# Attention output norm of a hybrid decoder layer: factor applied at PSUM emptying, sums behind the first recurrence scores

## The chip, the cores and the metric

The kernel runs on one core of one Trainium2 chip. The metric is the device time in microseconds (us) of one execution; three executions of the kernel before gave a median of 2974.84 us (2974.32 to 2976.3). The core has a matrix engine (PE, with its weight loads listed as PEld), a vector engine (DVE), an activation engine (ACT), a general engine (POOL) and a queue engine (SP) that only issues transfers here. Engines run their own instruction lists in order and meet at semaphores.

## The reference, cut to what matters

One decoder layer, 320 tokens (256 of a prompt, 64 of eight running sequences): a SwiGLU block, a mixer, a second SwiGLU block. The mixer's output is what the change touches:

```
def mixer_out(o_att, o_hg, og, attn_gain, hg_gain, w_out, dtype):
    a = rms_norm(o_att.reshape(B, T, ATT_WIDTH), attn_gain)          # over all 1024 columns
    h = rms_norm(o_hg, hg_gain).reshape(B, T, HG_WIDTH) * silu(og)   # over 128 columns a head
    return jnp.concatenate([a, h], axis=-1) @ w_out                  # 2048 x 2048
```

`o_att` is the result of three attention branches. `o_hg` is that of a gated linear recurrence (HGRN2) with eight heads, evaluated in chunks of 64 tokens. Since `rms_norm` divides a token's row by one number (the root of the mean of its squares), that division can be done before or after the product with `w_out`; the gain belongs to the columns of `o_att` and has to come before.

## The kernel before, in words

Everything lies with channels on the 128 partitions and the 320 tokens along the row. A matrix product of full precision is made from three products of rounded halves: a tile's high part (`xh`, `whi`/`ohi`, written by ACT as a rounding copy) and its rest (`xl`, `wlo`/`olo`, written by DVE as a difference). The attention output sits in `q2` (eight tiles of 128x320, `mixed(0)` to `mixed(7)`), the recurrence's output in `proj` (`mixed(8)` to `mixed(15)`).

The kernel runs the first SwiGLU block, then the input projection with the attention beside it (`pe_in`, `act_in`, `dve_in`), then the mixer's end (`mix_pe`, `mix_act`, `mix_dve`, lines 1971 to 2078), then the second SwiGLU block. The mixer's end begins when the last attention output is copied to `q2` (semaphore `s_o`). The order on each engine is written out by hand:

- Attention norm. ACT squares the eight tiles into two buffers (`act_att_squares`, L1687), PE sums the squares over partitions with a matrix of ones into `bank[7]` (`pe_att_sums`, L1695), ACT takes the root (L1689), DVE the reciprocal (`dve_att_scale`, L1700) and scales the eight tiles in place (L1703). Then ACT writes `xh` (`act_mixed_hi`, L1708) and DVE `xl` (`dve_mixed_lo`, L1712).
- Recurrence of chunk c. DVE forms differences of decays (`dve_decays`, L1827 to L1831), ACT takes their exponentials (`act_decays`, `act_carried`, L1794 to L1803), DVE multiplies them by keys and queries (`dve_decayed`, L1845 to L1850), PE makes the scores (`pe_hgrn_scores`, L1759) and turns the keys (L1766), DVE masks the scores (`dve_masked`, L1862), ACT copies the turned keys (`act_keys`, L1813), PE makes the results (`pe_hgrn_results`, L1779, L1781, and L1786 into banks 6 and 7), DVE takes them (`dve_results`).
- Output projection. It is cut into 32 half tiles: number i from 0 to 15 multiplies the attention half of `w_out` (rows 0 to 1023), 16 to 31 the recurrence half. For each, ACT and DVE split the weights (`act_out` L1721, `dve_out` L1725), PE makes 24 matmuls (`pe_out`, L1744 to L1746), DVE adds the result to `xt` (`dve_out_evict`, L1733).

These are interleaved in 20 beats b. Even beats 0 to 8 hold the scores of chunk b/2, odd beats its results; from beat 10 on there is one head of the eight short sequences a beat (`pe_head`, `dve_head`), and from beat 12 on a head's norm. `OUT_AT` says which half tile a beat makes: half tile b in beat b up to 10, then 11, 12, 13, 14, 15 in beats 12, 14, 17, 18, 19. ACT prepares the weights of half tile 1 (`act_out(1)`) and the exponentials of chunk 1 (`act_decays(1)`) at the start of its beat 0, and the turned keys of chunk 0 (`act_keys(0)`) behind them. `pe_hgrn_results(0)` waits for the masked scores and for these keys, and before L1786 for `o_rt`, since `bank[7]` has to be read first.

Of the kernel before, what the change touches and what calls it, by code (L numbers as in the profile page):

```python
# [13 lines left out]
F32 = mybir.dt.float32  # L14
F32R = mybir.dt.float32r
I32 = mybir.dt.int32
ALU = mybir.AluOpType
# [3 lines left out]
P = 128  # L21
D = 2048
KT = D // P
# [63 lines left out]
def build(nc, io, scr):  # L87
    ctx = ExitStack()
    with ctx:
# [3 lines left out]
        def at(name, off, shape, dt=F32):  # L93
            n = 4
            for d in shape[1:]:
                n *= d
            assert off * KB + n <= 207.8 * KB, (name, off, n)
            return nc.alloc_sbuf_tensor_at(name, shape, dt, offset=BASE + -(-int(off * KB) // 32) * 32)
# [131 lines left out]
        am = at("am", 14.125, [P, HG, 64])  # L230
        dk_ = at("dk", 46.125, [P, 2, HG * 160])
        ks_ = at("ks", 66.125, [P, 2, HG, 64])
        osq = at("osq", 70.125, [P, 2, T])
        ort = at("ort", 72.625, [P, T])
        vt = at("vt", 92.125, [P, 3, HG * P])
        kst = at("kst", 104.125, [P, HG * P])
        vm_ = at("vm", 140.125, [64, 2, NB, P])
# [1442 lines left out]
        def mixed(x):  # L1680
            return q2[:, x // 4, x % 4, :] if x < 8 else proj[:, T_HI + x - 8, :]

        def act_att_squares(act):
            for x in range(8):
                if x >= 2:
                    act.wait_ge(s["o_ss"], x - 1)
                act.activation(osq[:, x % 2, :], mixed(x), ACT.Square).then_inc(s["o_sq"], 1)  # L1687
            act.wait_ge(s["o_ss"], 8)
            act.activation(ort[:, :], bank[7][:, 0:T], ACT.Sqrt, scale=1.0 / 1024, bias=eps_c[:, 0:1]  # L1689
                           ).then_inc(s["o_rt"], 1)  # L1690

        def pe_att_sums(pe):
            for x in range(8):
                pe.wait_ge(s["o_sq"], x + 1)
                pe.matmul(bank[7][:, 0:T], ones[:, :], osq[:, x % 2, :], start=x == 0, stop=x == 7  # L1695
                          ).then_inc(s["o_ss"], 1)

        def dve_att_scale(dve):
            dve.wait_ge(s["o_rt"], 1)
            dve.reciprocal(ors[:, :], ort[:, :]).then_inc(s["o_rs"], 1)  # L1700
            dve.wait_ge(s["o_rs"], 1)
            for x in range(8):
                dve.scalar_tensor_tensor(out=mixed(x), in0=mixed(x), scalar=gain_att[:, x:x + 1],  # L1703
                                         in1=ors[:, :], op0=ALU.mult, op1=ALU.mult).then_inc(s["o_ap"], 1)

        def act_mixed_hi(act, x):
            act.wait_ge(s["o_ap"], x + 1)
            act.activation(xh[:, x, :], mixed(x), ACT.Copy).then_inc(s["x_hi"], 1)  # L1708

        def dve_mixed_lo(dve, x):  # L1710
            dve.wait_ge(s["x_hi"], x + 1)
            dve.tensor_tensor(xl[:, x, :], mixed(x), xh[:, x, :].bitcast(F32), ALU.subtract).then_inc(s["x_lo"], 1)  # L1712


        def act_out(act, i):
# [9 lines left out]
            dve.tensor_tensor(olo[:, i % 2, :], oraw[:, out_buffer(i), :], ohi[:, i % 2, :].bitcast(F32), ALU.subtract  # L1725
                              ).then_inc(s["o_lo"], 1)

        def dve_out_evict(dve, i):
            m = i % KT
            dve.wait_ge(s["o_done"], i + 1)  # L1730
            if i == 0:
                dve.wait_ge(s["xt_ld"], 16)
            dve.tensor_tensor(xt[:, m, :], xt[:, m, :], bank[i % 2][:, 0:T], ALU.add).then_inc(s["o_ev"], 1)  # L1733

        def pe_out(pe, i):
            pe.wait_ge(s["o_lo"], i + 1)
            if i >= 2:
                pe.wait_ge(s["o_ev"], i - 1)
            for k in range(8):
                x = 8 * (i // KT) + k  # L1740
                if i % KT == 0:
                    pe.wait_ge(s["x_lo"], x + 1)
                c = slice(k * P, (k + 1) * P)
                pe.matmul(bank[i % 2][:, 0:T], ohi[:, i % 2, c], xh[:, x, :], start=k == 0, stop=False)  # L1744
                pe.matmul(bank[i % 2][:, 0:T], ohi[:, i % 2, c], xl[:, x, :], start=False, stop=False)  # L1745
                mm = pe.matmul(bank[i % 2][:, 0:T], olo[:, i % 2, c], xh[:, x, :], start=False, stop=k == 7)  # L1746
            mm.then_inc(s["o_done"], 1)
# [223 lines left out]
        def mix_pe(pe):  # L1971
            pe_in(pe)
            pe.wait_ge(s["ev"], EV_IN)
            pe.wait_ge(s["s_o"], 4 * NB + 1)
            pe_att_sums(pe)
            pe.wait_ge(s["hv_eva"], 3)
            pe.wait_ge(s["hv_evd"], 3)
            for b in range(BEATS):
                if b < 2 * (NC + 1):
                    if b % 2 == 0:  # L1980
                        pe_hgrn_scores(pe, b // 2)
                    elif b // 2 < NC:
                        pe_hgrn_results(pe, b // 2)
                elif b - 10 < HG:
                    pe_head(pe, b - 10)
                if b >= 12:
                    pe_head_sum(pe, b - 12)
                if b in OUT_AT:
                    pe_out(pe, OUT_AT[b])
            for i in range(KT, N_OUT):  # L1990
                pe_out(pe, i)

        def mix_act(act):
            act_in(act)
            act_out(act, 0)
            act.wait_ge(s["s_o"], 4 * NB + 1)
            act_att_squares(act)
            act.wait_ge(s["h_cum"], HG)
            act_decays(act, 0)
            act_carried(act, 0)  # L2000
            for x in range(8):
                act_mixed_hi(act, x)
            for b in range(BEATS + 1):
                if b in OUT_AT:
                    act_out(act, OUT_AT[b] + 1)
                if b < 2 * (NC + 1):
                    if b % 2 == 0:
                        if b // 2 < NC:
                            act_decays(act, b // 2 + 1)
                        act_keys(act, b // 2)  # L2010
                    elif b // 2 < NC:
                        act_carried(act, b // 2 + 1)
                    else:
                        act.activation(flat(proj[:, T_HG:T_HG + HG, :]), flat(proj[:, T_HG:T_HG + HG, :]), ACT.Silu)
                        act_head_values(act, 0)
                        act_head_values(act, 1)
                if 0 <= b - 9 < HG and b >= 11:
                    act_head_values(act, b - 9)
                if 0 <= b - 11 < HG:
                    act_head_square(act, b - 11)  # L2020
                if 0 <= b - 12 < HG:
                    act_head_root(act, b - 12)
                if 0 <= b - 13 < HG:
                    act_mixed_hi(act, 8 + b - 13)
            for i in range(KT, N_OUT):
                if i + 1 < N_OUT:
                    act_out(act, i + 1)
                if i > KT:
                    act_next_x(act, i - KT - 1)
# [7 lines left out]
        def mix_dve(dve):  # L2037
            link = Chain(dve, s["dve_chain"])
            dve_in(dve, link)
            link(dve.memset(am[:, :, :], 0.0))  # L2040
            dve_out(dve, 0)
            dve.wait_ge(s["h_cum"], HG)
            dve_decays(dve, 0)
            dve_att_scale(dve)
            dve_decayed(dve, link, 0)
            for x in range(8):
                dve_mixed_lo(dve, x)
            for b in range(BEATS + 1):
                if b < 2 * NC:
                    if b % 2 == 0:  # L2050
                        dve_decays(dve, b // 2 + 1)
                    else:
                        dve_decayed(dve, link, b // 2 + 1)
                if b in OUT_AT:
                    i = OUT_AT[b]
                    if i:
                        dve_out_evict(dve, i - 1)
                    dve_out(dve, i + 1)
                if b < 2 * (NC + 1):
                    if b % 2 == 0:  # L2060
                        dve_masked(dve, b // 2)
                    elif b // 2 < NC:
                        dve_results(dve, link, b // 2)
                if 0 <= b - 10 < HG:
                    dve_head(dve, link, b - 10)
                if 0 <= b - 12 < HG:
                    dve_head_scale(dve, link, b - 12)
                if 0 <= b - 13 < HG:
                    dve_mixed_lo(dve, 8 + b - 13)
            for i in range(KT, N_OUT):  # L2070
                dve_out_evict(dve, i - 1)
                if i + 1 < N_OUT:
                    dve_out(dve, i + 1)
                if i >= KT + 2:
                    dve_split_x(dve, 2, i - KT - 2)
            dve_out_evict(dve, N_OUT - 1)
            for m in (KT - 2, KT - 1):
                dve_split_x(dve, 2, m)

# [239 lines left out]
```

## Time and profile before

| | us |
|---|---|
| median of three runs | 2974.84 |
| the profiled execution, as timed | 2973.01 |
| its span in the profile | 2971.2 |
| PE busy | 2911.9 |
| DVE busy | 1474.5 |
| ACT busy | 988.1 |
| POOL busy | 98.5 |

The span is the time from the first to the last recorded instruction; 1.8 us lie around it. The mean granted clock of PE was 0.979 of full speed. The page gives busy times for the whole kernel, and the change touches about 250 of its 2971 us (1772 to 2024), so the rows further down are from that stretch. Times in them count from the start of the span.

### The profile page before, as it was taken

The numbers are of one execution on the slowest core, as the hardware profiler recorded it, in microseconds if no ns is written. First come the engines' busy times: TensorE is split into PE (matmuls) and PEld (weight loads), VectorE is DVE, ScalarE is ACT, GpSimd is POOL, SyncE is SP. The second block draws the span as 40 slices with busy tenths as digits, with TensorE's granted clock in tenths as the row PEclk, the third lists the DMA queues.
The fourth block names the chain that finished last, engine by engine and source line by source line (L and its number), as shares of the span: only waits on it lengthen the run. The fifth ranks groups of instructions, "written<-read, shape, count | busy, mean of one in ns | idle before, by whom it ended". The sixth has DMA issues, their size and how long they took to land.

```text
span 2971.2 us, 46821 instructions
## 1 busy us (share of the span) xinstructions
PE 2911.9 (98%) x18952; PEld 2760.5 (93%) x18952; DVE 1474.5 (50%) x1844; ACT 988.1 (33%) x1161; POOL 98.5 (3%) x169
## 2 busy tenths in 40 slices
PE   8999999999999999999999999999999999999999
PEld 5778999999999999998888888789999999999999
DVE  3424444434445444456666667585445434444433
ACT  3433232222323233333332243444433223323222
POOL 2110000000000010110000000010000000000000
PEclk9999999999999999999999997799999999999999
DMA  7364555455545454542336642335545455555354
GB/s 214 100 197 122 146 155 155 127 146 170 151 145 152 121 165 153 195 152 108 103 112 204 207 164 80 111 124 166 152 144 152 122 147 171 149 148 155 116 150 139
DMA packets 637321, 437.46 MB, mean 147 GB/s; under 512 B 20109, under 2 KB 621901, under 8 KB 629661
## 3 DMA queue, kind: packets, MB, share of 16 engines
q1 hardware_dynamic: 634210, 419.13, 46.6%
q0 software_dynamic: 2608, 13.71, 1.5%
q10 hardware_dynamic: 380, 2.93, 0.3%
q8 instruction: 83, 1.36, 0.2%
q14 instruction: 40, 0.33, 0.0%
HBM read 422.33 MB, written 21.65 MB: 149 GB/s over the span
## 4 chain that ended last, share of the span: by engine, by line
PE 95%; DVE 3%; ACT 1%; issue 1%; DMA 0%; ACTq 0%; DVEq 0%
PE bank L410 21%; PE bank L412 21%; PE bank L411 21%; PE bank L748 4%; PE bank L750 4%; PE bank L749 4%; PE bank L673 2%; PE bank L675 2%; PE bank L674 2%; PE bank L1368 2%; PE bank L1744 1%; PE bank L1745 1%; PE bank L1746 1%; PE bank L1197 1%; PE bank L1913 1%
## 5 line engine op out<-in xcount | busy, mean ns | idle before, releaser
L410 PE MATMUL bank<-xh,whi 128*128 128x320 f32 x2816 | 871.5, 309 | 1.3 <-DVE wlo L324 1.3
L411 PE MATMUL bank<-xl,whi 128*128 128x320 f32 x2816 | 871.1, 309 | 0.0
L412 PE MATMUL bank<-xh,wlo 128*128 128x320 f32 x2816 | 871.1, 309 | 0.0
L324 DVE TENSOR_TENSOR wlo<-wraw,whi 128x2048 fp32r<-128x2048 f32 (+1 forms) x305 | 612.6, 2008 | 490.0 <-ACT whi L320 489.1
L320 ACT ACTIVATE whi<-wraw 128x2048 fp32r<-128x2048 f32 (+1 forms) x305 | 513.2, 1683 | 721.5 <-PE bank L412 721.4
L410 PEld LDWEIGHTS bank<-xh,whi 128*128 128x128 f32 x2816 | 529.6, 188 | 2.0 <-issue 1.9
L411 PEld LDWEIGHTS bank<-xl,whi 128*128 128x128 f32 x2816 | 529.7, 188 | 0.0
L412 PEld LDWEIGHTS bank<-xh,wlo 128*128 128x128 f32 x2816 | 529.5, 188 | 0.0
L410 PE MATMUL bank<-hh,whi 128*128 128x320 f32 x1408 | 438.3, 311 | 9.1 <-DVE hl L378 9.1
L411 PE MATMUL bank<-hl,whi 128*128 128x320 f32 x1408 | 437.8, 311 | 0.0
L412 PE MATMUL bank<-hh,wlo 128*128 128x320 f32 x1408 | 437.6, 311 | 0.0
L410 PEld LDWEIGHTS bank<-hh,whi 128*128 128x128 f32 x1408 | 266.7, 189 | 10.2 <-DVE hl L378 10.2
L748 PE MATMUL bank<-xh,whi 128*128 128x320 f32 (+1 forms) x848 | 272.6, 322 | 2.4 <-DVE wlo L733 1.3
L412 PEld LDWEIGHTS bank<-hh,wlo 128*128 128x128 f32 x1408 | 266.8, 189 | 0.0
L411 PEld LDWEIGHTS bank<-hl,whi 128*128 128x128 f32 x1408 | 266.8, 189 | 0.0
L750 PE MATMUL bank<-xh,wlo 128*128 128x320 f32 (+1 forms) x848 | 264.2, 312 | 0.0
L749 PE MATMUL bank<-xl,whi 128*128 128x320 f32 (+1 forms) x848 | 264.0, 311 | 0.0
L340 ACT ACTIVATE sg<-tg 128x320 f32<-128x320 f32 x88 | 41.6, 472 | 448.2 <-DVE tg L362 448.1
L748 PEld LDWEIGHTS bank<-xh,whi 128*128 128x128 f32 (+1 forms) x848 | 160.3, 189 | 27.1 <-issue 24.1
L728 ACT ACTIVATE whi<-wraw 128x2048 fp32r<-128x2048 f32 x52 | 99.4, 1912 | 251.5 <-PE bank L750 245.3
L362 DVE TENSOR_TENSOR tg<-bank,rs 128x320 f32<-128x320 f32 x88 | 43.3, 492 | 243.5 <-PE bank L412 243.5
L749 PEld LDWEIGHTS bank<-xl,whi 128*128 128x128 f32 (+1 forms) x848 | 160.4, 189 | 0.7
(338 smaller groups left out, 3014.0 us busy)
## 6 DMA issues: line engine op xcount, KB each, us to landing
wraw<-in_w_ffn_gate_up SPq DMA_DIRECT2D x176, 1024.0 KB, 5.4
wraw<-in_w_ffn_down SPq DMA_DIRECT2D x128, 704.0 KB, 4.5
wraw<-in_w_mix SPq DMA_DIRECT2D x52, 1024.0 KB, 4.9
pages<-in_cache_cmp SPq DMA_DIRECT2D x128, 128.0 KB, 2.0
oraw<-in_w_mix_out SPq DMA_DIRECT2D x32, 512.0 KB, 3.3
k_sel<-in_slc_k SPq DMA_DIRECT2D x64, 128.0 KB, 2.0
s_v<-in_slc_v SPq DMA_DIRECT2D x64, 128.0 KB
o_win_sample<-in_state_win_kv POOLq DMA_DIRECT2D x8, 1008.0 KB, 15.4
```

The costliest lines, as they stand in the source:

```text
L320: act.activation(whi[:, a % 2, 0:size], wraw[:, a % RAW, 0:size], ACT.Copy).then_inc(s["hi_ready"], 1)
L324: dve.tensor_tensor(wlo[:, a % 2, 0:size], wraw[:, a % RAW, 0:size], whi[:, a % 2, 0:size].bitcast(F32), ALU.subtract).then_inc(s["lo_read ...
L410: pe.matmul(b, whi[:, a % 2, c], h[:, kk, :], start=first, stop=False)
L411: pe.matmul(b, whi[:, a % 2, c], lo_[:, kk, :], start=False, stop=False)
L412: mm = pe.matmul(b, wlo[:, a % 2, c], h[:, kk, :], start=False, stop=end)
L673: pe.matmul(bank[b0 + et][:, :], w1h[:, j, r, e], hi, start=(j, r) == (0, 0), stop=False)
L674: pe.matmul(bank[b0 + et][:, :], w1h[:, j, r, e], lo, start=False, stop=False)
L675: mm = pe.matmul(bank[b0 + et][:, :], w1l[:, j, r, e], hi, start=False, stop=(j, r) == (7, 1))
L728: act.activation(whi[:, g % 2, 0:size], wraw[:, a % 2, 0:size], ACT.Copy).then_inc(s["hi_ready"], 1)
L748: pe.matmul(o, whi[:, g % 2, c], xh[:, k, :], start=k == 0, stop=False)
L749: pe.matmul(o, whi[:, g % 2, c], xl[:, k, :], start=False, stop=False)
L750: mm = pe.matmul(o, wlo[:, g % 2, c], xh[:, k, :], start=False, stop=k == KT - 1)
```

## The change

The attention tiles are no longer scaled before the product. ACT writes `xh` as gain times the raw tile, DVE `xl` as gain times the raw tile minus `xh`. The token's factor `ors` is multiplied in when DVE empties a half tile 0 to 15: `otmp = bank * ors`, then `xt += otmp`, two instructions with a wait between them where there was one. Half tiles 16 to 31 are emptied as before.

The sums: the squares have four buffers, ACT makes the first four ahead of the exponentials of chunk 0 and the other four after the eight `xh`; PE makes its sums at the end of beat 0, behind the scores of chunk 0 and half tile 0, where it made them first. The root and reciprocal are now two ACT instructions, `Ln` and `Exp` with scale -0.5, both ahead of ACT's beat 0. DVE loses its reciprocal and the eight scalings, and splits the weights of half tile 0 behind `dve_decayed(0)` and no longer ahead of `dve_decays(0)`.

```diff
-        def act_att_squares(act):
-            for x in range(8):
-                if x >= 2:
-                    act.wait_ge(s["o_ss"], x - 1)
-                act.activation(osq[:, x % 2, :], mixed(x), ACT.Square).then_inc(s["o_sq"], 1)
+        def act_att_square(act, x):
+            if x >= 4:
+                act.wait_ge(s["o_ss"], x - 3)
+            act.activation(osq[:, x % 4, :], mixed(x), ACT.Square).then_inc(s["o_sq"], 1)
+
+        def act_att_root(act):
             act.wait_ge(s["o_ss"], 8)
-            act.activation(ort[:, :], bank[7][:, 0:T], ACT.Sqrt, scale=1.0 / 1024, bias=eps_c[:, 0:1]
-                           ).then_inc(s["o_rt"], 1)
+            act.wait_ge(s["ev"], EV_IN)
+            act.activation(otmp[:, :], bank[7][:, 0:T], ACT.Ln, scale=1.0 / 1024, bias=eps_c[:, 0:1]).then_inc(s["o_rt"], 1)
+            act.wait_ge(s["o_rt"], 1)
+            act.activation(ors[:, :], otmp[:, :], ACT.Exp, scale=-0.5).then_inc(s["o_rs"], 1)
...
-        def dve_att_scale(dve):
-            dve.wait_ge(s["o_rt"], 1)
-            dve.reciprocal(ors[:, :], ort[:, :]).then_inc(s["o_rs"], 1)
-            dve.wait_ge(s["o_rs"], 1)
-            for x in range(8):
-                dve.scalar_tensor_tensor(out=mixed(x), in0=mixed(x), scalar=gain_att[:, x:x + 1],
-                                         in1=ors[:, :], op0=ALU.mult, op1=ALU.mult).then_inc(s["o_ap"], 1)
-
         def act_mixed_hi(act, x):
-            act.wait_ge(s["o_ap"], x + 1)
-            act.activation(xh[:, x, :], mixed(x), ACT.Copy).then_inc(s["x_hi"], 1)
+            if x < 8:
+                act.activation(xh[:, x, :], mixed(x), ACT.Copy, scale=gain_att[:, x:x + 1]).then_inc(s["x_hi"], 1)
+            else:
+                act.wait_ge(s["o_ap"], x - 7)
+                act.activation(xh[:, x, :], mixed(x), ACT.Copy).then_inc(s["x_hi"], 1)
...
+            if x < 8:
+                dve.scalar_tensor_tensor(out=xl[:, x, :], in0=mixed(x), scalar=gain_att[:, x:x + 1],
+                                         in1=xh[:, x, :].bitcast(F32), op0=ALU.mult, op1=ALU.subtract).then_inc(s["x_lo"], 1)
+            else:
+                dve.tensor_tensor(xl[:, x, :], mixed(x), xh[:, x, :].bitcast(F32), ALU.subtract).then_inc(s["x_lo"], 1)
...
-        def dve_out_evict(dve, i):
+        def dve_out_evict(dve, link, i):
...
-            dve.tensor_tensor(xt[:, m, :], xt[:, m, :], bank[i % 2][:, 0:T], ALU.add).then_inc(s["o_ev"], 1)
+                dve.wait_ge(s["o_rs"], 1)
+            if i < KT:
+                if i:
+                    dve.wait_ge(s["o_ev"], i)
+                link(dve.tensor_tensor(otmp[:, :], bank[i % 2][:, 0:T], ors[:, :], ALU.mult))
+                dve.tensor_tensor(xt[:, m, :], xt[:, m, :], otmp[:, :], ALU.add).then_inc(s["o_ev"], 1)
+            else:
+                dve.tensor_tensor(xt[:, m, :], xt[:, m, :], bank[i % 2][:, 0:T], ALU.add).then_inc(s["o_ev"], 1)
...
             pe.wait_ge(s["s_o"], 4 * NB + 1)
-            pe_att_sums(pe)
             pe.wait_ge(s["hv_eva"], 3)
...
                 if b in OUT_AT:
                     pe_out(pe, OUT_AT[b])
+                if b == 0:
+                    pe_att_sums(pe)
...
-            act_att_squares(act)
+            for x in range(4):
+                act_att_square(act, x)
             act.wait_ge(s["h_cum"], HG)
             act_decays(act, 0)
             act_carried(act, 0)
             for x in range(8):
                 act_mixed_hi(act, x)
+            for x in range(4, 8):
+                act_att_square(act, x)
+            act_att_root(act)
             for b in range(BEATS + 1):
...
-            dve_out(dve, 0)
             dve.wait_ge(s["h_cum"], HG)
             dve_decays(dve, 0)
-            dve_att_scale(dve)
             dve_decayed(dve, link, 0)
+            dve_out(dve, 0)
             for x in range(8):
                 dve_mixed_lo(dve, x)
```

## Rows read from the trace of the kernel before

**Rows 1.** Page: busy time per engine; the chain that ended last, by engine.
```profile
PE 2911.9 (98%) x18952; PEld 2760.5 (93%) x18952; DVE 1474.5 (50%) x1844; ACT 988.1 (33%) x1161; POOL 98.5 (3%) x169
...
PE 95%; DVE 3%; ACT 1%; issue 1%; DMA 0%; ACTq 0%; DVEq 0%
```
**Rows 2.** Chain that ended last, in order: start us, us on the chain, what.
```profile
1779.53 2.16 DVE ors L1700
1781.72 3.79 DVE q L1703 x8
...
1798.08 2.00 PE bank L1779 x16
```
**Rows 3.** Timeline of ACT: start us, us, instruction, idle before it and releaser.
```profile
1772.49 0.83 ACT L1687 ACTIVATE osq<-q 128x320 f32<-128x320 f32 x2 [5.02 <-DVE q L1554]
...
1777.67 1.28 ACT L1689 ACT_TABLE_LOAD   x1
1778.97 0.53 ACT L1689 ACTIVATE ort<-bank,eps_c 128x320 f32<-128x320 f32 x1
1779.51 1.28 ACT L1794 ACT_TABLE_LOAD   x1
...
1784.20 2.97 ACT L1708 ACTIVATE xh<-q 128x320 fp32r<-128x320 f32 x8
```
**Rows 4.** Timeline of DVE, the same stretch.
```profile
1773.14 1.23 DVE L1725 TENSOR_TENSOR olo<-oraw,ohi 128x1024 fp32r<-128x1024 f32 x1
1774.29 0.29 DVE L1827 TENSOR_TENSOR dq<-proj 128x128 f32<-128x128 f32 x1
...
1776.70 0.69 DVE L1831 TENSOR_TENSOR ks<-proj 128x512 f32<-128x512 f32 x1
...
1785.42 0.29 DVE L1845 TENSOR_TENSOR dq<-dq,proj 128x128 f32<-128x128 f32 x1
...
1789.66 3.31 DVE L1712 TENSOR_TENSOR xl<-q,xh 128x320 fp32r<-128x320 f32 x8
```
**Rows 5.** Timeline of PE and its weight loads (PEld), 1774 to 1808.
```profile
1774.44 0.30 PEld L1695 LDWEIGHTS bank<-osq,ones 128*128 128x128 f32 x2 [0.53 <-ACT osq L1687]
1774.97 0.30 PEld L1695 LDWEIGHTS bank<-osq,ones 128*128 128x128 f32 x2 [0.24 <-ACT osq L1687]
...
1786.18 4.71 PE L1759 MATMUL bank<-dq,dk 128*16 128x16 f32 x64 [7.67 <-DVE dk L1846]
...
1792.39 0.61 PE L1744 MATMUL bank<-xh,ohi 128*128 128x320 f32 x1
...
1796.86 0.31 PE L1746 MATMUL bank<-xh,olo 128*128 128x320 f32 x1
...
1802.18 0.63 PE L1744 MATMUL bank<-xh,ohi 128*128 128x320 f32 x1
...
1807.08 2.83 PE L1759 MATMUL bank<-dq,dk 128*16 128x16 f32 x64
```
**Rows 6.** Timeline of ACT one beat pair later (chunk 1).
```profile
1807.25 1.06 ACT L1721 ACTIVATE ohi<-oraw 128x1024 fp32r<-128x1024 f32 x1 [7.95 <-PE bank L1746]
...
1811.09 1.07 ACT L1813 ACTIVATE kst<-bank 64x512 f32<-64x512 f32 x2
```
**Rows 7.** A 1 us window: busy of PE, PEld, DVE, ACT, POOL; PEclk; DMA.
```profile
1781.00:1782.00 1.00, 0.00 (x0) 0.00 (x0) 0.96 (x2) 1.00 (x6) 0.00 (x0) 0.50 1.04 422
```
**Rows 8.** Timeline of PE: the same 16 matmuls in chunk 0 and chunk 1.
```profile
1799.92 2.33 PE L1786 MATMUL bank<-vt,kst 64*128 64x128 f32 x16
...
1821.33 3.78 PE L1786 MATMUL bank<-vt,kst 64*128 64x128 f32 x16
```
**Rows 9.** Nearest DVE rows: by line, duration ns min/median/max; page group, mean ns.
```profile
L426 DVE SCALAR_TENSOR_TENSOR xl<-xt,gain,xh x32: 544/1108/1167, 60.9 to 2024.8; 128x320 fp32r<-128x320 f32 x32
...
L362 DVE TENSOR_TENSOR tg<-bank,rs 128x320 f32<-128x320 f32 x88 | 43.3, 492 | 243.5 <-PE bank L412 243.5
```
**Rows 10.** Chain that ended last, in the last beats.
```profile
1963.11 0.40 DVE xt L1733
```

More of the change, by code:

```diff
@@ L232, in build @@
         ks_ = at("ks", 66.125, [P, 2, HG, 64])
-        osq = at("osq", 70.125, [P, 2, T])
-        ort = at("ort", 72.625, [P, T])
+        osq = at("osq", 70.125, [P, 4, T])
+        otmp = at("otmp", 206.5, [P, T])
         vt = at("vt", 92.125, [P, 3, HG * P])
@@ L1694, in pe_att_sums @@
                 pe.wait_ge(s["o_sq"], x + 1)
-                pe.matmul(bank[7][:, 0:T], ones[:, :], osq[:, x % 2, :], start=x == 0, stop=x == 7
+                pe.matmul(bank[7][:, 0:T], ones[:, :], osq[:, x % 4, :], start=x == 0, stop=x == 7
                           ).then_inc(s["o_ss"], 1)
-        def dve_att_scale(dve):
-            dve.wait_ge(s["o_rt"], 1)
-            dve.reciprocal(ors[:, :], ort[:, :]).then_inc(s["o_rs"], 1)
-            dve.wait_ge(s["o_rs"], 1)
-            for x in range(8):
-                dve.scalar_tensor_tensor(out=mixed(x), in0=mixed(x), scalar=gain_att[:, x:x + 1],
-                                         in1=ors[:, :], op0=ALU.mult, op1=ALU.mult).then_inc(s["o_ap"], 1)
-        def act_mixed_hi(act, x):
-            act.wait_ge(s["o_ap"], x + 1)
-            act.activation(xh[:, x, :], mixed(x), ACT.Copy).then_inc(s["x_hi"], 1)
+        def act_mixed_hi(act, x):
+            if x < 8:
[3 more added lines that the diff above has]
+                act.activation(xh[:, x, :], mixed(x), ACT.Copy).then_inc(s["x_hi"], 1)
         def dve_mixed_lo(dve, x):
             dve.wait_ge(s["x_hi"], x + 1)
-            dve.tensor_tensor(xl[:, x, :], mixed(x), xh[:, x, :].bitcast(F32), ALU.subtract).then_inc(s["x_lo"], 1)
+            if x < 8:
[3 more added lines that the diff above has]
+                dve.tensor_tensor(xl[:, x, :], mixed(x), xh[:, x, :].bitcast(F32), ALU.subtract).then_inc(s["x_lo"], 1)
         def act_out(act, i):
@@ L2056, in mix_dve @@
                     if i:
-                        dve_out_evict(dve, i - 1)
+                        dve_out_evict(dve, link, i - 1)
                     dve_out(dve, i + 1)
@@ L2070, in mix_dve @@
             for i in range(KT, N_OUT):
-                dve_out_evict(dve, i - 1)
+                dve_out_evict(dve, link, i - 1)
                 if i + 1 < N_OUT:
@@ L2075, in mix_dve @@
                     dve_split_x(dve, 2, i - KT - 2)
-            dve_out_evict(dve, N_OUT - 1)
+            dve_out_evict(dve, link, N_OUT - 1)
             for m in (KT - 2, KT - 1):
```

## The prediction

> **What bounds the kernel now.** First the busy times and the chain by engine [rows 1]: PE is busy 98% and carries 95% of the chain, so a change counts for what PE is kept from or given. Then the chain in order of time at the start of the mixer's end, where it leaves PE: it runs through DVE's reciprocal and eight scalings [rows 2]. The timelines of the three engines show why [rows 3 to 5]. The last attention output is there at about 1772.45, when ACT starts to square. PE sums as the squares come, then has nothing for 7.67 us, and starts the scores at 1786.18 [rows 5]: 13.7 us after the outputs. The reciprocal (2.15) and the eight scalings (3.79) stand between the root and `dve_decayed(0)` [rows 2, 4], though the scores need none of them. The reader should also see the clock: at 1781 the granted clock is 0.50, the lower of its two levels (1.2 of 2.4 GHz), 2.5 us into the 7.67 us in which PE is idle [rows 5, 7]; the scores take 4.71 us there, and the same 64 matmuls 2.83 us at 1807.08 [rows 5]. Behind that PE is nearly continuous: half tile 0 from 1792.39 to 1797.17, results of chunk 0 from 1798.08 to 1802.18, half tile 1 to 1807.08.
>
> **Part 1, the scores come earlier.** ACT makes four squares with no wait: two took 0.83, a further one costs 0.37 (eight copies of that size in 2.97), so 1772.49 + 0.83 + 0.74 = 1774.05 [rows 3]. Then comes an exponential, whose table has to be loaded, 1.28 us [rows 3]: 1775.3. DVE no longer splits half tile 0 first (1773.14 to 1774.29), so its differences start 1.15 earlier, at 1773.1, and end at 1776.2 instead of 1777.39 [rows 4]. The first exponentials are done by 1775.9, so `dve_decayed(0)` starts at 1776.2 and not at 1785.42: 9.2 us earlier. The scores follow at 1776.96. PE has been idle for 5.1 us there and I take the lower clock, as before: scores and turned keys took 6.2 us (1786.18 to 1792.39), so PE is ready for half tile 0 at 1783.2.
> What half tile 0 needs: DVE ends `dve_decayed(0)` 4.24 us after its start (1785.42 to 1789.66 [rows 4]) at 1780.4, splits the weights (1.23) until 1781.7, and writes eight `xl`. These are now three-operand instructions; the eight old scalings took 3.79, so they end at 1785.5. Another such instruction that writes `xl`, L426, took 0.544 at least and 1.167 at most [rows 9]; POOL worked beside the slow ones, and here it doesn't, so I take 0.47 each; at 1.1 it would be 1790.4 and 3 us later. Each k-step of PE takes 0.6 us or more, so `xl` hides behind PE. ACT's exponentials of chunk 0 took 3.4 (1780.8 to 1784.20), so the `xh` start at 1778.7; even at twice their 0.37 they end at 1784.6, ahead of DVE. Half tile 0 takes its 4.8 us (full clock 3.5, lower clock throughout 6.4): 1788.0.
>
> **Part 2, what is put back in front of the results of chunk 0.** The sums now stand alone on PE. One tile's two passes are 0.53 apart [rows 5], eight are 4.3: until 1792.3. With four buffers the later squares keep up (0.47 each). Now ACT is what PE waits for. Everything that ACT has in beat 0 is queued behind the root: the weights of half tile 1, the exponentials of chunk 1, the turned keys of chunk 0. From the last sum: 0.05 until `Ln`, 0.53 (as the root, which reads the same bank [rows 3]); a load of the exponential's table, 1.28; the start of `Exp` to its successor 0.4; and then from `act_out` to the end of `act_keys` 4.9, as at 1807.25 to 1812.16 [rows 6]. With 0.1 for the hand-over that is 7.2. The load for `Ln` comes right behind the last square, as the root's did at 1777.67 ahead of the wait for the sums [rows 3], and takes 1.28 of the 2 us that are left of the sums, so it is hidden. DVE's way (weights of half tile 1, mask of 0.9) is shorter by 1.5. So PE starts the results at 1792.3 + 7.2 = 1799.5 and not at 1798.08: the 9.2 us are gone, and 1.4 more. The sum: -9.2 + 4.3 (sums) + 7.2 (gap) - 0.9 (the gap that was there) = +1.4.
>
> **Part 3, the clock behind the gap.** PE is idle for 7.2 us, much like the 7.67 after which it was at 0.50 [rows 5, 7]. The results of chunk 0 ran in 4.1 us, nearly all at full clock. L1786 took 2.33 there and 3.78 in chunk 1 at the lower clock [rows 8]; with the L1779 part in the same proportion and the 0.4 us that were already slow, 4.1 becomes about 7.0: +2.9. Half tile 1 took 4.9 with over half of it at the lower clock; it could take 4.9 to 6.4, I take 5.4: +0.5. Nothing there is hidden, since the scores of chunk 1 wait on PE alone (their operands are ready near 1802.5). So scores 1 start 1.4 + 2.9 + 0.5 = 4.8 us late. From there PE carries the chain as before.
>
> **Part 4, emptying.** Sixteen half tiles get a product in front of the sum. The same product, PSUM times a row factor, took 0.492 [rows 9]; the sum waits for it to end, so each costs about 0.52 of DVE, 8.3 in all. In beats 1 to 10 DVE waits for PE between them, and PE needs an emptied bank only two half tiles later: nothing. In the last beats DVE is full and the chain runs through it; the emptying of half tile 14 lies on it with 0.40 [rows 10] and gets +0.52, that of 15 comes beside an ACT copy and gets about +0.4. Together +0.9. The others have waits of 0.6 us or more near them that take it up.
>
> **Edits with one answer.** The scaling by gain in the `xh` copy and the `xl` instruction, the memory moves and the SP queue (its load of half tile 4 waits for `o_lo`, now 1781.7 instead of 1774.4, and isn't needed for some 50 us) cost nothing: they lie beside PE.
>
> **Sum.** +1.4 + 2.9 + 0.5 + 0.9 = +5.7 us. The profiled execution took 2973.0 and would take 2978.7; the median of the runs is 1.8 above it, so 2974.84 + 5.7 = 2980.5. That is 0.19%, and about 0.2% (5.95 us) is what a measurement of this kernel can tell from no change.
>
> **The rivals.**
> One table for both. If `Ln` and `Exp` are served by one loaded table, the load behind `Ln` is gone (-1.28), and perhaps the one ahead of the first exponentials too, since `Ln` ran last before it (-1.28): +3.1, 2977.9. In the rows every change of function between root and exponential has its load [rows 3], and none shows `Ln` followed by an exponential, so the trace can't decide. The Trainium skill (ScalarE: Activation LUTs, section Table sets: the hidden batching unit) says that ln then exp needs a single load, as one set has both; by that page this rival would be the likeliest. I give it 0.15, since a loader that picks a set for `Ln` alone needn't pick that one.
> DVE becomes the bound in the last beats. If all of the six products from half tile 10 on land on the chain and not only two, Part 4 is 3.1 instead of 0.9, and if `xl` or half tile 1 take their slower values, one or two more: +7.9 to +10, 2983. For it: DVE is almost without a gap from 1957 to 1970. Against it: PE is the one that is waited for until then. It decides once the waits of 0.6 us near an emptying are smaller than 0.52. 0.2.
> The clock holds, the other side. If the granted clock stays full in both gaps, scores and turned keys take 3.8 instead of 6.2, half tile 0 3.5 instead of 4.8, the results their 4.1, half tile 1 3.5 instead of 4.9. Results then start at 1795.8 (-2.3), half tile 1 ends at 1803.4 (-3.7), with Part 4 -2.8: 2972.0, a little faster. It decides if PE keeps the full level across an idle time of 5 us. The 0.50 after 2.5 us of idleness speaks against it [rows 7]. 0.1.
> The ACT queue isn't what the results wait for. If the gap of 7.2 shrank to the old 0.9, the results would start at 1793.2 with the clock kept: -4.9, -1.4 for half tile 1, +0.9: 2969.4. The written order excludes it, unless I misread it: 0.05.
>
> **How the numbers follow.** Forecast 0.5, one table 0.15, DVE 0.2, clock 0.1, queue 0.05. The forecast's own spread is about 2.5 us (half tile 0 within -1.3 and +1.6, half tile 1 within -0.5 and +1.0, and the later chunks, whose slow parts can shift by one or two us each way once everything starts at another moment), and half of it lies on each side of 0.2%. Same: 0.25 + 0.15 + 0.1 and a little = 0.49. Slower: 0.25 + 0.2 = 0.46. Faster: 0.05. The range leaves out the queue case and the far ends of the others: 2973.0 to 2985.5.
>
> **What would show it.** Scores 0 (L1759) starting near 1777; sums on PE right behind half tile 0, for 4.3 us; then an idle PE of about 7 us, released by ACT's L1813 copy (`kst`); a table load between `Ln` and `Exp`; a granted clock of 0.50 when the results of chunk 0 start; scores 1 near 1812 instead of 1807.08; and in the last beats an `otmp` product on the chain. Wrong would be: scores that start later than 1778, results that start before 1798, `xl` instructions of 1.1 us, or a full clock in the results.

## The result, and the profile after

The changed kernel took 2981.53 us (median of 13), the kernel before 2974.79 us beside it: a ratio of 1.0023 with a 95% interval of 1.0015 to 1.003, or +6.7 us (+4.5 to +8.9). Measured once more (e6 below) it was 1.0019 (1.001 to 1.0028). It is slower, by an amount that just shows. Forecast was 2980.5, +5.7.

The profiled execution of the changed kernel took 2980.55 us, its span is 2978.7. First the chain that ended last, in order of time (start us, us on the chain, what), from the scores of chunk 0 to the results; it answers to [rows 2]. Lines have moved: scores are L1768, the sums L1698, results L1788 and L1795, half tiles L1753 to L1755, `Ln` L1691, `Exp` L1693, exponentials L1803, keys L1822.

```profile
1772.64 4.70 PE bank L1768 x64
1777.34 1.85 PE bank L1775 x8
...
1783.96 4.32 PE bank L1698 x16
...
1788.31 0.53 ACT otmp L1691
...
1790.14 0.47 ACT ors L1693
...
1793.79 0.52 ACT ks L1805
1794.31 0.97 ACT kst L1822 x2
1795.28 0.14 issue
1795.42 3.65 PE bank L1788 x16
1799.06 3.52 PE bank L1795 x16
```

DVE's reciprocal and the eight scalings are gone from it, and ACT has come in: the root, half tile 1's weights, the exponentials and the keys. The timeline of PE (start, us, instruction, idle before it and releaser), for [rows 5] and [rows 8]:

```profile
1772.64 4.70 PE L1768 MATMUL bank<-dq,dk 128*16 128x16 f32 x64 [5.12 <-DVE dk L1855]
...
1783.80 4.47 PE L1698 MATMUL bank<-osq,ones 128*128 128x320 f32 x16
1795.42 3.65 PE L1788 MATMUL bank<-am,vt 64*128 64x64 f32 x16 [7.15 <-ACT kst L1822]
1798.86 3.72 PE L1795 MATMUL bank<-vt,kst 64*128 64x128 f32 x16
...
1807.67 2.83 PE L1768 MATMUL bank<-dq,dk 128*16 128x16 f32 x64
```

The 7.67 us of idleness ahead of the scores [rows 5] are 5.12 now, but 7.15 us stand ahead of the results, where there was under one. And the timeline of ACT, for [rows 3]:

```profile
1784.54 2.08 ACT L1686 ACTIVATE osq<-q 128x320 f32<-128x320 f32 x4 [6.36 <-PE bank L1698]
1786.64 1.28 ACT L1691 ACT_TABLE_LOAD   x1
1788.31 0.53 ACT L1691 ACTIVATE otmp<-bank,eps_c 128x320 f32<-128x320 f32 x1 [0.39 <-PE bank L1698]
1788.85 1.28 ACT L1693 ACT_TABLE_LOAD   x1
1790.14 0.47 ACT L1693 ACTIVATE ors<-otmp 128x320 f32<-128x320 f32 x1
```

ACT stood still for 6.36 us until PE had made the first sum, and everything for chunk 1 stood behind it. There is a load ahead of `Ln`, hidden in the wait for the sums, and one between `Ln` and `Exp`, which is not.

The two profiles don't start the mixer's end at the same moment: the last copy of an attention output ends at 1772.45 us before and at 1768.17 after, over work that the change doesn't touch. So the places are counted from that copy here. The runs e1 to e9 are told below; e7 and e8 stand on top of e2, and e4 and e9 are the kernel before with useless matmuls added. "Half tile 17" is where PE starts it behind its last idle time; "rest" is from there to the end of the span.

| us after the last attention output | scores 0 | results 0 | scores 1 | half tile 15 | half tile 17 | rest |
|---|---|---|---|---|---|---|
| before | 13.73 | 25.63 | 34.63 | 188.86 | 198.14 | 1000.6 |
| before, 2nd profile (e5) | 13.73 | 25.63 | 33.11 | 190.36 | 199.64 | 1000.7 |
| after | 4.47 | 27.25 | 39.51 | 197.99 | 208.18 | 1002.4 |
| after, 2nd profile (e6) | 4.47 | 27.24 | 39.50 | 198.01 | 208.20 | 1002.3 |
| e1, one addition | 4.47 | 27.27 | 39.53 | 198.01 | 207.29 | 1000.2 |
| e2, ACT's order | 4.47 | 20.40 | 29.38 | 187.86 | 198.05 | 1002.3 |
| e3, PE kept busy | 4.47 | 27.45 | 36.43 | 194.99 | 205.18 | 1002.4 |
| e4, before, PE kept busy | 14.79 | 26.77 | 35.78 | 194.40 | 203.68 | 1000.4 |
| e7, e2 and filler at half tile 17 | 4.47 | 20.40 | 29.41 | 187.77 | 197.96 | 998.3 |
| e8, e7 and filler at the norm | 4.48 | 20.41 | 29.42 | 187.99 | 198.17 | 995.2 |
| e9, before, filler at the norm | 13.72 | 25.62 | 34.62 | 193.02 | 202.31 | 996.7 |

Three things stand in it beside the forecast. The kernel before had its two profiles in its quicker executions (2973.0 both; its 13 times beside the changed kernel reach from 2971.95 to 2979.2). From scores 1 to half tile 15 they take 154.2 and 157.3 us, all others 158.4 to 158.6, and e9 is among these although its kernel is the kernel before up to that place. And, without a filler behind half tile 16, the rest of the kernel is longer by 1.6 us or more wherever half tiles 0 to 15 are emptied with the product. The start differs too: the last copy ends at 1770.90 to 1772.45 us in the four profiles of the kernel before and its variants, and at 1768.17 to 1771.27 in the seven with the change. No run explains that difference, and it is part of every median.

### The profile page after: what moved, and what is told of

It is laid out like the page before. It is cut to its first block, busy times and chain, and to the rows that moved or that the text cites. A ratio compares the mean times of both kernels' runs of the same rounds, so it can differ in the third digit from the quotient of the medians.

```text
span 2978.7 us, 46843 instructions
## 1 busy us (share of the span) xinstructions
PE 2917.1 (98%) x18952; PEld 2764.4 (93%) x18952; DVE 1478.4 (50%) x1851; ACT 990.0 (33%) x1163; POOL 98.8 (3%) x169
## 3 DMA queue, kind: packets, MB, share of 16 engines
q8 instruction: 83, 1.36, 0.2%
## 4 chain that ended last, share of the span: by engine, by line
PE 95%; DVE 2%; ACT 1%; issue 1%; DMA 0%; ACTq 0%; DVEq 0%
PE bank L410 21%; PE bank L412 21%; PE bank L411 21%; PE bank L748 4%; PE bank L750 4%; PE bank L749 4%; PE bank L673 2%; PE bank L675 2%; PE bank L674 2%; PE bank L1368 2%; PE bank L1753 1%; PE bank L1754 1%; PE bank L1755 1%; PE bank L1197 1%; PE bank L1922 1%
```

## The experiments

**e1: what the second instruction of the emptying costs.** The product is left out, and with it the token's factor.

```diff
-                link(dve.tensor_tensor(otmp[:, :], bank[i % 2][:, 0:T], ors[:, :], ALU.mult))
-                dve.tensor_tensor(xt[:, m, :], xt[:, m, :], otmp[:, :], ALU.add).then_inc(s["o_ev"], 1)
+                dve.tensor_tensor(xt[:, m, :], xt[:, m, :], bank[i % 2][:, 0:T], ALU.add).then_inc(s["o_ev"], 1)
```

> The changed kernel with half tiles 0 to 15 emptied by one addition, as before the change; the token's factor is left out of the attention half, so this part of the computation is missing. My theory: the second instruction matters only where the chain runs through DVE (half tiles 14 and 15), so the delay against the kernel before stays near 4.9 us at the scores of chunk 1, and the +0.9 us between the heads and half tile 16 goes: about +5.8 us against the kernel before instead of +6.7 (2980.6 against 2974.8). Rival 'DVE is the bound in the last beats': 3 us or more come back, +3.7 or less. Rival 'the emptying costs nothing': +6.7 as the changed kernel.

Measured: 2978.99 us, ratio 1.0016 (1.0007 to 1.0025); against the changed kernel's median that is -2.5 (the intervals of the two ratios overlap, so the places decide). The table shows where. Up to half tile 15 the two profiles agree within 0.02 us: the longer emptyings until then cost nothing. At half tile 17 e1 is 0.89 us earlier, the 0.9 of the forecast. And its rest is 2.2 us shorter, which I had not expected. The windows of 4 us behind the start of half tile 17 tell that (length, busy of PE, PEld, DVE, ACT and POOL with their counts, granted clock, DMA share and GB/s). First the changed kernel:

```profile
1976.00:1980.00 4.00, 3.65 (x14) 3.65 (x15) 1.83 (x3) 1.06 (x3) 0.87 (x1) 0.57 0.51 143
```

and e1 at the same place:

```profile
1975.00:1979.00 4.00, 3.51 (x24) 3.51 (x25) 1.97 (x3) 1.59 (x3) 0.87 (x1) 1.00 0.53 156
```

PE makes 14 matmuls at a clock of 0.57 in the one and 24 at 1.00 in the other. The timelines of PE show what comes before. In the changed kernel:

```profile
1973.66 0.41 PE L1753 MATMUL bank<-xh,ohi 128*128 128x320 f32 x1 [0.68 <-DVE xl L1714]
...
1976.35 0.62 PE L1753 MATMUL bank<-xh,ohi 128*128 128x320 f32 x1 [1.36 <-DVE olo L1727]
1976.77 0.47 PE L1754 MATMUL bank<-xl,ohi 128*128 128x320 f32 x1
```

and in the kernel before:

```profile
1968.28 0.41 PE L1744 MATMUL bank<-xh,ohi 128*128 128x320 f32 x1 [0.41 <-DVE xl L1712]
...
1970.59 0.42 PE L1744 MATMUL bank<-xh,ohi 128*128 128x320 f32 x1 [0.98 <-DVE olo L1725]
```

The two idle times, in half tile 16 and ahead of 17, are 0.68 and 1.36 us in the changed kernel and 0.41 and 0.98 in the kernel before, as in e5, e4, e9 and e1. The five profiles with one addition keep the clock there, those with the product (after, e6, e2, e3) lose it. So the expectation of 0.9 was a third of the price, and the rival's 3 us nearly right in size, though not in place: the bound doesn't move to DVE in the last beats, PE's clock falls.

**e2: is it ACT's queue that the results wait for?** The four late squares, `Ln` and `Exp` go behind what ACT has for chunk 1.

```diff
-            for x in range(4, 8):
-                act_att_square(act, x)
-            act_att_root(act)
             for b in range(BEATS + 1):
...
                         act_keys(act, b // 2)
+                        if b == 0:
+                            for x in range(4, 8):
+                                act_att_square(act, x)
+                            act_att_root(act)
```

> The changed kernel with only ACT's order changed: squares 4 to 7, Ln and Exp come behind act_out(1), act_decays(1) and act_keys(0) of beat 0 instead of ahead of them. My theory, ACT's queue is what the results of chunk 0 wait for: keys are copied by about 1786 in the clock of the changed kernel's profile, the sums end near 1788.5, the results start there and not at 1795.4 (-7), PE keeps the full clock and L1788+L1795 take 4.2 us instead of 7.2 (-3), together -9 to -10 us: about 2972, 3 us under the kernel before. Rival 'DVE or PE, not ACT, holds the results': no change, 2981.5. Rival 'the gap goes but the low clock stays': -7, 2974.5.

Measured: 2970.64 us, ratio 0.9983 (0.9974 to 0.9992), 10.9 us under the changed kernel's median and 4 under the kernel before. PE's timeline in e2, where the sums now run into the results:

```profile
1784.12 4.81 PE L1698 MATMUL bank<-osq,ones 128*128 128x320 f32 x16
1788.87 2.00 PE L1788 MATMUL bank<-am,vt 64*128 64x64 f32 x16
1790.70 2.11 PE L1795 MATMUL bank<-vt,kst 64*128 64x128 f32 x16
```

and ACT's, with the keys ahead of the squares:

```profile
1785.05 1.05 ACT L1822 ACTIVATE kst<-bank 64x512 f32<-64x512 f32 x2
1786.01 1.53 ACT L1686 ACTIVATE osq<-q 128x320 f32<-128x320 f32 x4
1787.56 1.28 ACT L1691 ACT_TABLE_LOAD   x1
1788.97 0.53 ACT L1691 ACTIVATE otmp<-bank,eps_c 128x320 f32<-128x320 f32 x1
```

The results start 20.40 us after the last output (27.25 in the changed kernel): -6.9 for the gap. They take 3.9 instead of 7.2: -3.2 for the clock. Scores 1 come 10.1 us earlier. Both forecasts of 7 and 3 held; the rivals are out.

**e3: what of it is the clock alone?** Order and waits as in the changed kernel; PE is given 13 useless products for the time in which it waited.

```diff
                 if b == 0:
                     pe_att_sums(pe)
+                    for k in range(13):
+                        pe.matmul(bank[6][:, 0:T], ones[:, :], proj[:, T_HG + k % 8, :], start=True, stop=True)
```

> The changed kernel with 13 matmuls without a use (ones with a 128x320 tile, 0.53 us each, into a bank that the results overwrite) behind the sums, so that PE is busy through the 7.15 us in which it waited. The order and ACT's way are untouched. My theory, the idle time costs twice, once as a wait and once through the granted clock: the results still start 27.9 us after the last attention output, but at a clock of 1.00; L1788+L1795 take about 4.2 instead of 7.2 us and half tile 1 4.9 or less: -3 to -4 us against the changed kernel, about 2978. Rival 'the clock falls for another reason than idleness': no change, 2981.5. Rival 'the filler delays the results': slower than 2981.5.

Measured: 2977.98 us, ratio 1.0014 (1.0005 to 1.0023). PE's timeline in e3:

```profile
1789.88 7.16 PE L2001 MATMUL bank<-proj,ones 128*128 128x320 f32 x26
1797.20 1.97 PE L1788 MATMUL bank<-am,vt 64*128 64x64 f32 x16 [0.15 <-ACT kst L1822]
1799.01 2.00 PE L1795 MATMUL bank<-vt,kst 64*128 64x128 f32 x16
```

The results start as late as before the edit (27.45), still released by ACT's keys, and now take 3.8 us instead of 7.2. Half tile 1 gained nothing (5.3 against 5.2): the clock fell at about 1801, one half tile later. Scores 1 are 3.1 us earlier. So of the 10.1 us that e2 gives back, 3.1 are the clock that the idle time costs and 7.0 the idle time itself.

**e4: the same for the gap ahead of the scores, in the kernel before.**

```diff
             pe.wait_ge(s["hv_evd"], 3)
+            for k in range(13):
+                pe.matmul(bank[6][:, 0:T], ones[:, :], proj[:, T_HG + k % 8, :], start=True, stop=True)
             for b in range(BEATS):
```

> The kernel before with 13 such matmuls between the sums and the scores of chunk 0, where PE was idle for 7.67 us. If the clock theory holds: scores and turned keys take 3.8 instead of 6.2 us and half tile 0 3.5 instead of 4.8, -3.7 us: about 2971. The decays' products feed the scores, so a part of the scores' gain can be lost to DVE: then -2.5, 2972.3. Rival 'the clock falls for another reason': no change, 2974.8.

Measured: 2975.0 us, ratio 1.0002 (0.9993 to 1.0011). The expectation fell. The windows of e4:

```profile
1771.00:1772.00 1.00, 0.23 (x1) 0.26 (x2) 0.80 (x4) 0.83 (x2) 0.00 (x0) 0.61 0.00 0
...
1787.00:1788.00 1.00, 0.88 (x22) 0.78 (x20) 0.97 (x3) 0.94 (x1) 0.00 (x0) 1.00 1.17 384
1788.00:1789.00 1.00, 0.97 (x13) 0.87 (x12) 1.00 (x3) 0.00 (x0) 0.00 (x0) 0.65 1.01 403
```

PE is at 1.00 when the scores begin at 1785.91, and falls to 0.50 in their midst, where PE is busy for 0.88 to 0.97 of a window. Those scores are 64 matmuls of 16 columns that here also wait for DVE from one part to the next. The scores took 4.27 instead of 4.71, the turned keys 1.92 as before, and half tile 0 took 5.3 instead of 4.8. What the filler gained was lost there, and 1.1 us more had been lost to a fall at 1771 that the first profile didn't have. So the long idle time is one way to the lower clock (e3 takes it away and the clock stays), but the clock also falls while PE works. That it is these matmuls of few columns that lower it is my guess; nothing here varied them.

**e5 and e6: the two kernels again, for a second profile.**

> The kernel before, unchanged, for a second profile. In the first one, half tile 15 starts 188.8 us after the last attention output and half tile 1's end 34.6 us after it; the changed kernel and the runs e1 to e4 all lose 4.2 to 4.4 us more than it between these two points. If the first profile of before was a lucky one for the granted clock (my theory), this one starts half tile 15 at about 193 (34.6 us unchanged). Rival 'the change makes the heads slower': 188.8 again.

> The changed kernel, unchanged, for a second profile and more times. Theory: scores of chunk 1 at 39.5 us after the last attention output, half tile 15 at about 198, 2981 us. If the clock in the heads varies from execution to execution, half tile 15 can be 4 us earlier or later.

e5 took 2973.04 us (one run), e6 2980.98 us, ratio 1.0019 (1.001 to 1.0028). The changed kernel repeats itself to 0.02 us at every place of the table up to half tile 17. The kernel before does not: its half tile 1 took 5.0 us in the first profile and 3.8 in the second, and its heads 3 us more. The 193 that I expected of e5 was not reached (190.4), nor did it repeat 188.8, so e5 alone leaves the matter half settled: the same program differs by 3 us between scores 1 and half tile 15, with 34.1 and 37.6 us lost there to the granted clock (1 minus it, summed). e9 below settles it: up to half tile 15 it is the kernel before, and it took 158.4 us between the two and started half tile 15 at 193.0, the changed kernel's pace (39.3 us lost in both). So the first profile was a lucky one, and the change doesn't make the heads slower.

**e7 and e8: keeping the clock where PE idles for a moment.** On top of e2, two useless products ahead of half tile 17 (e7), and six more around the sum of the second SwiGLU's norm (e8).

```diff
             for i in range(KT, N_OUT):
+                if i == KT + 1:
+                    pe_idle_filler(pe, 2)
                 pe_out(pe, i)
...
+            pe_idle_filler(pe, 4)
             pe_norm(pe, 2)
+            pe_idle_filler(pe, 2)
```

with `pe_idle_filler(pe, n)`: n times `pe.matmul(bank[5][:, 0:T], ones[:, :], q2[:, 0, k % 4, :], start=True, stop=True)`.

> The kernel of e2 (squares 4 to 7, Ln and Exp behind act_keys(0)) plus two matmuls without a use (1.07 us) on PE ahead of half tile 17, where PE is idle for 1.3 us because the emptying of half tile 15 now takes two instructions. In all three profiles with the product the granted clock falls to about 0.5 there for some 3 us, in the three without it stays at 1.00, and the time from half tile 16 to the end is 1002.3 against 1000.4 us. Theory: the longer gap lowers the clock and this is the 1.9 us; the filler keeps it: 1000.4 again, 2968.7 in all. Rival 'the 1.9 us are DVE's work in the following half tiles': no change, 2970.6.

> e7 plus four such matmuls ahead of the sum of the second SwiGLU's norm and two behind it, where PE is idle for 2.5 and 1.4 us and then runs some 8 us at a granted clock of 0.50. Theory: with PE busy the clock stays, and 8 us of half speed become 4: -3 to -4 against e7, 2965. Rival 'the clock falls there all the same': as e7. Rival 'the filler holds up the norm': up to +1 against e7.

Measured: e7 2964.94 us, ratio 0.9966 (0.9954 to 0.9978); e8 2964.33 us, ratio 0.9958 (0.9945 to 0.9972). The window of e7 behind the start of half tile 17, at 1968.31, with 26 matmuls:

```profile
1968.00:1972.00 4.00, 3.72 (x26) 3.69 (x26) 1.79 (x3) 1.03 (x3) 0.87 (x1) 1.00 0.57 165
```

and the stretch of the norm, in e2 and then in e8:

```profile
2024.00:2032.00 8.00, 6.58 (x27) 6.18 (x26) 6.05 (x3) 3.72 (x3) 0.00 (x0) 0.57 1.03 308
```

```profile
2024.00:2032.00 8.00, 7.66 (x50) 7.07 (x49) 5.46 (x3) 3.58 (x3) 0.00 (x0) 1.00 0.92 271
```

Summing 1 minus the granted clock from half tile 16 to the end gives the time lost there: 6.8 us in both profiles of before and in e1, 8.5 in both of after and in e2, 3.4 in e7, 1.7 in e9, 0.0 in e8. The rest of the kernel follows: 1000.6, 1002.3, 998.3, 996.7, 995.2 us. But not all of it lies at the fillers' places. Half tile 17 is 1.7 of it with the product and no filler, the norm 3.4 (1.7 in e7, nothing in e8 and e9), and two single falls later in the second SwiGLU block 1.7 each, in the kernel before near 2344 and 2812 us, behind idle times of 2.35 us. e7 and e9 have one of these two and e8 has none, though e8 waits there just as long. PE in the kernel before, then in e8:

```profile
2343.08 0.41 PE L410 MATMUL bank<-hh,whi 128*128 128x320 f32 x1 [2.35 <-DVE hl L378]
```

```profile
2337.61 0.41 PE L410 MATMUL bank<-hh,whi 128*128 128x320 f32 x1 [2.34 <-DVE hl L378]
```

and the windows behind these two starts:

```profile
2344.00:2347.00 3.00, 3.00 (x14) 3.00 (x13) 0.58 (x1) 0.00 (x0) 0.00 (x0) 0.53 0.23 61
```

```profile
2338.00:2341.00 3.00, 3.00 (x23) 3.00 (x22) 1.12 (x1) 0.00 (x0) 0.00 (x0) 1.00 0.08 22
```

So an idle time of one length is followed by a fall in one execution and not in another, and no run here shows what decides. At half tile 17 e7 did what was expected. That its rest is 4.0 us shorter than e2's, and its median 5.7 us lower where 1.9 was forecast, is in part a shorter fall at the norm (3 to 4 us long instead of 7) and one later fall less, neither of which two matmuls ahead of half tile 17 explain. In the same way 1.7 of the 3.4 us of lost time between e7 and e8 are the norm's and 1.7 the later fall. e8's median gain over e7 is small (0.6 us, the intervals overlap), though its profile's rest is 3.1 shorter; e7's six times reach from 2961.4 to 2968.4, so the median doesn't settle the size of that last step.

**e9: the norm's filler alone, in the kernel before.** The same six products around `pe_norm(pe, 2)`, nothing else.

> The kernel before with only the six matmuls of e8 around the norm's sum, nothing else. It tells what share of e8's gain belongs to them and not to the change. Its two profiles without them lose 3.4 us to the clock there (7 us at 0.50). Theory: -3.4, about 0.9989 of the kernel before; then of e8's -12.5 us some 9 are the changed order with e7's filler. Rival 'filler at this place does nothing without the changed order': 1.000.

Measured: 2972.9 us, ratio 0.9992 (0.9983 to 1.0001), so -1.6 us by the medians, -2.4 by the ratio, and no change at all lies within the interval: the times don't decide between theory and rival. The profile does for the place: there is no fall at the norm. Its rest of 996.7 us is 3.9 shorter than before, one later fall less among it, and half tile 17 starts at 202.3. Of e8's 12 us against the kernel before, this filler alone makes about a fifth by the medians, and up to 5 us by the end of the interval.

## Why the prediction was right, and where not

**Scores, 9.2 us earlier: right.** 13.73 became 4.47, so 9.26, with the lower clock (4.70 us for the same 64 matmuls). The `xl` instructions took 0.47 each, not L426's 1.1 [rows 9].

**The gap ahead of the results, 7.2: right.** It was 7.15, by ACT's keys. The results started 1.62 us later than before (forecast 1.4), although the scores were 9.2 earlier. Moving ACT's late part back (e2) takes the gap away, so the cause is shown and not only argued.

**The clock behind the gap, +2.9: right.** 7.2 us for the results (forecast 7.0), at a clock of 0.50; with PE busy (e3) 3.8. Half tile 1 took 5.2 (5.4). Together scores 1 were 4.9 us late (4.8) against the first profile of before, and the same against e9; against e5, whose half tile 1 took 3.8 us, they were 6.4 late. So that this agrees to a tenth is partly luck. The size for half tile 1 is shown in neither direction, since e3 only pushed its slow part on.

**Emptying, +0.9: the term that was mis-sized.** The forecast went through the chain of the last beats and found +0.5 and +0.4 on DVE. That was 0.89, and the other fourteen did cost nothing. But it stopped at DVE. The longer wait of PE lowers its clock for half tile 17, and the rest of the kernel is 1.8 to 2.2 us longer: 2.5 in all by the medians, near 3 by the profiles. Part 3 had asked what PE does after an idle time of 7 us; the same question was due at one of 1.4.

**The sum.** 4.9 + 0.9 + 1.8 = 7.6 us by the profiles. Measured were 6.7 us, and the second time 4.8 by the medians or 5.7 by the ratio. No single pair of profiles shows the 7.6: at half tile 17 the changed kernel is 10.1 us later than the first profile of before, 8.5 later than e5 and 5.9 later than e9, as the heads took 154.2, 157.3 or 158.4 us, and its two profiles reach the last attention output between 4.3 us earlier and 0.4 us later than these three. So the terms are shown one by one, and that 5.7 came within 1.0 of the median is in part luck: the forecast left out 1.8 us and the executions differ by more than that.

**The rivals.** One table for both functions: out, there is a load ahead of each of the two. The Trainium skill (ScalarE: Activation LUTs, section Table sets: the hidden batching unit) says that ln then exp needs one load, since one set has both. This trace doesn't agree: a load of 1.28 us stands before `Ln` and another of 1.28 before `Exp`, and the measurement decides. DVE as the bound: not as told, yet its 3 us were there by way of the clock. The clock holds: out, 0.50 in both places. ACT's queue isn't it: out by e2.

**The chances.** 0.46 for slower and 0.49 for the same, where +0.23% came. The forecast lay a quarter of a us below the bound, so little more could be said; with the clock at half tile 17 it would have been 2982.3.

## What to carry to other kernels

When an operation is moved behind other work on one engine, look at the engine that it waits on in turn: here PE's sums went later and ACT's root kept its place, so ACT's list for the next chunk stood behind it and gave back all that had been gained. Moving both is worth 10 us, and the changed order then beats the kernel before. Price an idle time of PE twice, once as itself and once for the half speed behind it; where it can't be removed, a few useless matmuls that end before the wait does can keep the clock (e3, e7, e8), but they gained nothing ahead of the 64 small matmuls of the scores (e4). And take several profiles of one kernel before a difference of a few us in a long stretch is put down to a change: a single fall of the clock costs 1.7 us, and it comes in some executions and not in others.

## What the runs showed of the hardware that I had not expected

- A granted clock that fell behind idle times of 0.68 and 1.36 us in a dense stretch, and not behind 0.41 and 0.98, nor behind 0.68 and 0.28 with a filler between (e7, e8). That fall lost 1.7 us.
- A granted clock that fell at 2344 us behind an idle time of 2.35 us (before) and stayed at 1.00 behind one of 2.34 at the same place of the program (e8).
- A granted clock that fell while PE was busy for 0.88 to 0.97 of the windows, in the scores of chunk 0 (e4, 1788 us), though the same 64 at 1807.08 took 2.83 us at full clock [rows 5]. In e2 it fell from 1.00 at 1792.5 us with PE busy all the time since 1788, so that half tile 1 took 5.2 us with no wait ahead of it.
- Two profiles of one program that agree to 0.02 us over 200 us (after, e6), and two of another that differ by 3 us between scores 1 and half tile 15 (before, e5), with the granted clock lost there 34.1 and 37.6 us.
